# The decay and rate products of a hybrid block in three rounded passes on two row halves

## The chip, the cores and the metric

The kernel runs on all 8 cores of one Trainium2 chip. Each core computes 128 of the 1,024 output rows and needs the 1,024 tokens that end with its own. The metric is the device time of one execution in microseconds, taken on the slowest core; the lower the better.

## What is computed

One block of a streaming encoder in fp32: token mixing, cross-attention into 256 memory tokens, and a SwiGLU layer, each with its norms and a residual sum. The change is in the RWKV-7 branch of the token mixing, which the reference states so:

```python
z = p + (token_shift(p) - p) * shift_mix
r, k, v, zw, za, zg = jnp.split(z, [W, 2 * W, 3 * W, 3 * W + 64, 3 * W + 128], axis=-1)
w_log = -jax.nn.softplus(-(decay_base + jnp.tanh(zw) @ decay_up)) - 0.5
decay = jnp.exp(-jnp.exp(w_log))
a = jax.nn.sigmoid(iclr_base + za @ iclr_up)
g = jax.nn.sigmoid(zg) @ gate_up
...
# state S: S_t = S_{t-1} diag(w_t) - (S_{t-1} kk_t)(kk_t * a_t)^T + v_t k_t^T,  y_t = S_t r_t
```

There are 16 heads of 64 columns, worked on as 8 pairs of 128 columns. zw and za have 64 columns each, and `decay_up` and `iclr_up` are 64 x 1024. The two products with them, `tanh(zw) @ decay_up` and `za @ iclr_up`, are called the up products here.

## The kernel before

The program has three parts: a norm phase, in which x is loaded, normed and transposed; the mixing phase `mix_phase`; and a tail with the last projections, the cross-attention and the SwiGLU layer.

The mixing phase is software-pipelined by hand. It runs through iterations i = 0 to 9 and in each through 18 slots. For every engine a table names what it does in each slot: `PE_MIX` and `PE_NEXT` for TensorE, `ACT_SCAN`, `ACT_ATT`, `ACT_NEXT` and `ACT_FIRST` for ScalarE, `VEC_MIX` and `VEC_FIRST` for VectorE. In iteration i TensorE projects the columns of pair i (the "fill" entries), while the scan and the attention of pair i - 1 and the recurrence over chunks of pair i - 2 run between them ("seq1" to "seq14": one small product on TensorE, then one step `state` on VectorE, L1408, which the next seq needs). The engines run their queues in the written order and wait for each other by semaphores only. `PLACES` gives each product its PSUM banks; `filled` and `emptied` count their use.

Almost all projections are made in three rounded passes: ScalarE writes a copy of weights or activations in the type fp32r (the high part), VectorE or GpSimd subtracts it from the original (the low part), and TensorE sums high x high, high x low and low x high (L878 to L880). GpSimd makes the low parts of the weight blocks (L816), ScalarE their high parts (L1146).

The up products are made otherwise. `lora` (it lies in `mem_k`) holds the 64 channels of zw in partitions 0 to 63 and the 64 of za in partitions 64 to 127, for 1,024 tokens; it is made once, in iteration 0 (steps "l0" and "tanh"). `lup` holds the weights of pair i, 128 x 128, the same two halves one above the other; ScalarE's queue loads it for the next pair behind "up1". The steps "up0" (slot 5; in iteration 0 slot 6) and "up1" (slot 6; 7) make one half of the tokens each, two plain fp32 products of 64 rows, into two banks:

```python
for n in range(2):
    last = mm(banks[n], lup[rows[n], :], lora[rows[n], hs[part]], start=True, stop=True)   # L970
```

ScalarE then applies two sigmoids (L1231, L1232). The triangular inverse of the scan is made on VectorE by "levels" on `a_lanes` and `inverse_lanes` (L1565, L1567). Step "blocks" (slot 11) transposes the result into `inverse_blocks` (T32) and that into `inverse_blocks_T` (TT32), which TensorE reads in the product "D32" of slot 13. Step "A" (slot 1) writes `a_below` (AT) and then `a_lanes` for the next pair.

Of the kernel before, what the change touches and what calls it, by code (L numbers as in the profile page):

```python
# [24 lines left out]
F32 = mybir.dt.float32  # L25
# [328 lines left out]
def hybrid_block(nc, a, out):  # L354
    with ExitStack() as ctx:
# [14 lines left out]
        e.mem_k, e.mem_v = (e.sb(n, [P, SEQ]) for n in ("mem_k", "mem_v"))  # L370
# [40 lines left out]
def norm_phase(e):  # L411

    nc, d = e.nc, e.d
    with ExitStack() as ctx:
# [6 lines left out]
        par_in, rel_in, squared, eps_made, sd_made, rs_made, x_normed, transposed, hi_made, lo_made, ext_made = e.sem(  # L421
            "par_in", "rel_in", "squared", "eps_made", "sd_made", "rs_made", "x_normed", "transposed", "hi_made", "lo_made", "ext_made")
# [6 lines left out]
        def _(sp):  # L429
# [6 lines left out]
            sp.dma_start(ext[:, 511:511 + REL], d["rel_rev"]).then_inc(rel_in, 16)  # L436
# [5 lines left out]
            sp.wait_ge(ext_made, 2)  # L442
# [4 lines left out]
            sp.wait_ge(e.const_in, 16)  # L447

        @block.scalar
        def _(act):  # L450
            nc.scalar.preload_act_table_set(SQRT_SET)

            def root(i):
# [4 lines left out]
                if i == 0:  # L458
                    act.wait_ge(eps_made, 1)
# [26 lines left out]
        def _(vec):  # L486
# [16 lines left out]
            nc.vector.memset(eps[:], EPS).then_inc(eps_made, 1)  # L503
# [6 lines left out]
            vec.wait_ge(rel_in, 16)  # L510
            nc.vector.tensor_copy(ext[:, 0:511], ext[:, 511:512].broadcast_to([2 * PAIRS, 511])).then_inc(ext_made, 1)
            nc.vector.memset(ext[:, 511 + REL:EXT], 0.0).then_inc(ext_made, 1)
# [58 lines left out]
ACT_NEXT = {3: ["k"], 4: ["bias"], 5: ["up0"], 6: ["up1", "sq"], 7: ["v"], 8: ["exps"], 9: ["root"], 11: ["ak"], 12: ["start", "r"], 13: ["am", "aq"], 15: ["split ak"], 17: ["av"]}  # L571
ACT_FIRST = {**ACT_NEXT, 0: ["l0"], 4: ["tanh"], 5: [], 6: ["up0", "sq"], 7: ["up1", "v"], 8: ["bias"], 9: ["exps", "root"]}
# [6 lines left out]
    3: ["seq4", "sums", "levels 2", "seq5", "levels 2"],  # L579
# [14 lines left out]
VEC_FIRST = {0: ["l0"], 4: ["shift k"], 7: ["scan0"], 8: ["scan1", "shift v", "kk"], **{slot: VEC_MIX[slot] for slot in range(11, 17)}}  # L594
# [7 lines left out]
def mix_phase(e, mix):  # L602
# [6 lines left out]
    lora, a = e.mem_k, e.mem_v  # L609
    lup = sb("lora_up", [P, P])  # L610
    om = sb("one_minus", [P, Q_N])
# [253 lines left out]
    def _(pe):  # L865
# [23 lines left out]
        def step(name, i):  # L889
# [75 lines left out]
            elif name in ("up0", "up1"):  # L965
# [3 lines left out]
                for n in range(2):  # L969
                    last = mm(banks[n], lup[rows[n], :], lora[rows[n], hs[part]], start=True, stop=True)  # L970
# [1321 lines left out]
```

## Time and profile before

| | us |
|---|---|
| median of 3 runs | 856.51 |
| lowest and highest run | 856.14, 960.31 |
| the profiled execution | 854.44 |
| its span on the slowest core (core 4) | 852.6 |
| spans of the eight cores | 847.9 to 852.6 |
| granted TensorE clock of the cores | 0.998 to 1.000 |

The span is from the first to the last instruction of a core; what lies around it is 1.8 us. A profile's row for a matmul has its start and a modelled length. Matmuls are pipelined, so the time a product takes from TensorE is read from its start to the start of the next one, not from its length. TensorE has two rows here, PE for matmuls and PEld for weight loads. A plain fp32 product of this kernel leaves two matmul records, a rounded one leaves one.

### The profile page before, as it was taken

To read this page: it belongs to the slowest core of one execution; us is meant where nothing else is said; L and a number is where in the kernel's file an instruction comes from. 1 tells how busy PE (TensorE), PEld (TensorE's weight loads), DVE (VectorE), ACT (ScalarE), POOL (GpSimd) and SP (SyncE) were. 2 spreads that over 40 slices of the span, in tenths; PEclk is the share of its full clock that TensorE was granted. 3 is DMA by queue.
4 is the path that set the end of the run, shared out by engine and by line. 5 is a ranking of instruction groups with operands and counts; after the bars stand their busy time and mean duration, and the time that the engine had idled before them with its cause. 6 is when DMAs were issued, how large, how long until landed. Compare 5 with 4: busy or idle time off the path is not lost. (4 is left out here: it accounts for less than half of the span.)

```text
span 852.6 us, 20179 instructions; the slowest of 8 cores (847.9 to 852.6 us)
## 1 busy us (share of the span) xinstructions
PE 812.7 (95%) x8542; PEld 643.7 (75%) x8542; DVE 583.5 (68%) x1176; ACT 453.4 (53%) x692; POOL 114.6 (13%) x53
## 2 busy tenths in 40 slices
PE   3999999999999999999999999998999999999997
PEld 2778789769768877976986886795465677689975
DVE  3634687577668577757856857764466786389986
ACT  5655562546256346344635544532644366488875
POOL 0123212110311311211131131110006000000000
PEclk9999999999999999999999999999999999999999
DMA  8225222022132231203212122027994299989990
GB/s 262 86 79 166 72 77 88 28 89 88 52 83 68 57 84 54 89 27 91 88 52 79 41 86 76 31 64 207 334 276 174 89 286 331 311 249 326 322 348 34
DMA packets 37800, 116.00 MB, mean 136 GB/s; under 512 B 3888, under 2 KB 5056, under 8 KB 37712
## 3 DMA queue, kind: packets, MB, share of 16 engines
q1 hardware_dynamic: 31138, 101.22, 37.7%
q10 hardware_dynamic: 6574, 13.50, 5.1%
q8 instruction: 68, 1.11, 0.6%
q14 instruction: 20, 0.16, 0.1%
HBM read 114.13 MB, written 5.82 MB: 141 GB/s over the span
## 5 line engine op out<-in xcount | busy, mean ns | idle before, releaser
L878 PE MATMUL banks<-act_hi,w_hi 128*128 128x320 f32 (+1 forms) x484 | 186.1, 384 | 0.9 <-issue 0.6
L880 PE MATMUL banks<-act_hi,w_lo 128*128 128x320 f32 (+1 forms) x484 | 168.8, 349 | 0.0
L879 PE MATMUL banks<-act_lo,w_hi 128*128 128x320 f32 (+1 forms) x484 | 168.6, 348 | 0.0
L816 POOL TENSOR_TENSOR w_lo<-w_raw,w_hi 128x1024 fp32r<-128x1024 f32 x30 | 71.6, 2388 | 422.6 <-ACT w_hi L1146 422.6
L878 PEld LDWEIGHTS banks<-act_hi,w_hi 128*128 128x128 f32 x484 | 90.8, 188 | 27.0 <-issue 15.1
L880 PEld LDWEIGHTS banks<-act_hi,w_lo 128*128 128x128 f32 x484 | 90.9, 188 | 9.9
L879 PEld LDWEIGHTS banks<-act_lo,w_hi 128*128 128x128 f32 x484 | 91.2, 188 | 7.9 <-issue 1.9
L1565 DVE TENSOR_TENSOR lane_products<-a_lanes,inverse_lanes 128x126 f32<-128x126 f32 (+22 forms) x248 | 77.5, 313 | 5.4
L1408 DVE SCALAR_TENSOR_TENSOR state<-banks,chunk_decay,chunk_add 128x64 f32<-128x64 f32 x112 | 31.7, 283 | 70.2 <-PE banks L905 70.1
L1567 DVE TENSOR_TENSOR inverse_lanes<-inverse_lanes,lane_products 128x126 f32<-128x126 f32 (+22 forms) x248 | 63.7, 257 | 8.5
L251 DVE TENSOR_TENSOR unit_lo<-ring,unit_hi 128x704 fp32r<-128x704 f32 (+3 forms) x54 | 49.0, 925 | 6.6 <-ACT unit_hi L242 5.5
L263 PE MATMUL banks<-unit_hi,y_hi 128*128 128x352 f32 (+1 forms) x150 | 51.3, 342 | 2.0 <-DVE unit_lo L251 0.8
L905 PEld LDWEIGHTS banks<-state,chunk_map 64*64 64x64 f32 x416 | 20.2, 131 | 42.6 <-issue 36.6
L265 PE MATMUL banks<-unit_lo,y_hi 128*128 128x352 f32 (+1 forms) x150 | 49.6, 331 | 0.0
L264 PE MATMUL banks<-unit_hi,y_lo 128*128 128x352 f32 (+1 forms) x150 | 49.6, 331 | 0.0
L242 ACT ACTIVATE unit_hi<-ring 128x1024 fp32r<-128x1024 f32 (+1 forms) x44 | 40.3, 923 | 17.1 <-PE banks L281 7.5
L251 DVE TENSOR_TENSOR unit_lo<-tail_more_units,unit_hi 128x704 fp32r<-128x704 f32 (+1 forms) x39 | 38.3, 1014 | 4.7 <-ACT unit_hi L242 4.0
L1256 ACT ACTIVATE att_v<-banks 128x320 f32<-128x320 f32 x16 | 6.1, 435 | 63.2 <-PE banks L880 63.2
L242 ACT ACTIVATE unit_hi<-tail_more_units 128x704 fp32r<-128x704 f32 (+1 forms) x39 | 34.2, 894 | 5.8 <-PE banks L265 4.3
L955 PE MATMUL banks<-h_own,w_raw 128*128 128x129 f32 (+1 forms) x288 | 35.9, 277 | 0.8 <-DVE sig_gate L1403 0.8
L1604 DVE TENSOR_TENSOR row<-row,banks 128x1024 f32<-128x1024 f32 x8 | 9.8, 1221 | 39.1 <-PE banks L905 39.1
L955 PEld LDWEIGHTS banks<-h_own,w_raw 128*128 128x128 f32 x288 | 33.8, 191 | 1.5 <-DVE sig_gate L1403 1.0
(349 smaller groups left out, 1708.2 us busy)
## 6 DMA issues: line engine op xcount, KB each, us to landing
w_raw<-in_wblocks SPq DMA_DIRECT2D x51, 512.0 KB, 4.0
ring<-in_units SPq DMA_DIRECT2D x24, 512.0 KB, 11.6
tail_more_units<-in_ffn_units SPq DMA_DIRECT2D x24, 352.0 KB, 10.9
tail_more_units<-in_units SPq DMA_DIRECT2D x16, 512.0 KB, 17.8
ring<-in_ffn_units SPq DMA_DIRECT2D x22, 352.0 KB, 9.7
ring<-in_mix_units SPq DMA_DIRECT2D x14, 512.0 KB, 13.5
bias<-bias_scratch ACTq DMA_DIRECT2D x8, 640.0 KB, 4.4
bias_scratch<-ext_scratch ACTq DMA_DIRECT2D x7, 640.0 KB
```

Of the source, the lines that this page charges most:

```text
L242: e.nc.scalar.activation(e.u_whi[k % SPLIT_RING][:, 0:width_of(u)], e.units[SLOT_OF[u]][:, 0:width_of(u)], ACT.Copy).then_inc(e.u_high, 1)
L251: made = e.nc.vector.tensor_tensor(e.u_wlo[k % SPLIT_RING][:, part], e.units[SLOT_OF[u]][:, part], e.u_whi[k % SPLIT_RING][:, part].bitcas ...
L263: e.nc.tensor.matmul(to, hi, w_high, start=kt == first, stop=False)
L264: e.nc.tensor.matmul(to, lo, w_high, start=False, stop=False)
L265: last = e.nc.tensor.matmul(to, hi, w_low, start=False, stop=kt == last_kt)
L816: tt(wlo[:, n % SPLITS], loaded(pool, *SPLIT_BLOCKS[n]), whi[:, n % SPLITS].bitcast(F32), ALU.subtract).then_inc(w_lo, 1)
L878: mm(to, w_high[:, kt], e.hi[:, kt, cols], start=kt == 0, stop=False)
L879: mm(to, w_high[:, kt], e.lo[:, kt, cols], start=False, stop=False)
L880: last = mm(to, w_low[:, kt], e.hi[:, kt, cols], start=False, stop=kt == KT - 1)
L955: last = mm(banks[0][:, tokens], w[:, kt], e.h_own[:, kt, tokens], start=kt == 0, stop=kt == KT - 1)
L1565: tt(W, each(A_lane[:, s, s + 1:], pairs), row, ALU.mult).then_inc(inv, 1)
L1567: tt(T_lane[:, s + 1:, 0:pairs], T_lane[:, s + 1:, 0:pairs], W, ALU.subtract).then_inc(inv, 1)
```

## The change

Three edits:

1. The up products are made in three rounded passes. The high part of `lora` is written once by ScalarE (behind tanh) into a tile of its own, its low part by VectorE over `lora` itself. For every pair ScalarE writes the high part of the weights (`up high`, slot 1) and VectorE their low part over `lup` (`up low`, slot 3, behind "sums"). TensorE then makes six products of 64 rows in place of two plain ones, alternating between the two row halves.
2. `inverse_blocks` and `inverse_blocks_T` lie in the memory of `a_lanes`, and step "A" waits for two semaphores more before it writes `a_below` and `a_lanes`.
3. In the norm phase some semaphores are merged to stay within their number: the relative biases and the constants count on one, so that VectorE waits for both before it fills `ext`.

```diff
+        keys = e.arena("mem_k_rows", SEQ)
+        e.mem_k, e.lora_low = e.placed("mem_k", [P, SEQ], keys), e.placed("lora_low", [P, SEQ], keys, F32R)
...
-            vec.wait_ge(rel_in, 16)
+            vec.wait_ge(e.const_in, 32)
...
-ACT_NEXT = {3: ["k"], 4: ["bias"], 5: ["up0"], ...
+ACT_NEXT = {1: ["up high"], 3: ["k"], 4: ["bias"], 5: ["up0"], ...
-    3: ["seq4", "sums", "levels 2", "seq5", "levels 2"],
+    3: ["seq4", "sums", "up low", "levels 2", "seq5", "levels 2"],
-VEC_FIRST = {0: ["l0"], 4: ["shift k"], 7: ["scan0"], ...
+VEC_FIRST = {0: ["l0"], 4: ["shift k", "lora low", "up low"], 7: ["scan0"], ...
...
+    raw_up = nc.sbuf_base
     lup = sb("lora_up", [P, P])
+    lup_low = e.placed("lora_up_low", [P, P], raw_up, F32R)
+    lup_high = sb("lora_up_high", [P, P], F32R)
+    lora_high = sb("lora_high", [P, SEQ], F32R)
...
+    lanes = nc.sbuf_base
     A_lane = sb("a_lanes", [P, B32, B32])
+    T32, TT32 = (e.placed(n, [P, HALF], lanes + k * HALF * 4) for k, n in enumerate(("inverse_blocks", "inverse_blocks_T")))
...
-    T32, TT32 = (sb(n, [P, HALF]) for n in ("inverse_blocks", "inverse_blocks_T"))
...
-                pe.wait_ge(lup_in, 16 * (i + 1))
-                pe.wait_ge(tanh_made, 1)
-                for n in range(2):
-                    last = mm(banks[n], lup[rows[n], :], lora[rows[n], hs[part]], start=True, stop=True)
+                pe.wait_ge(up_lo, i + 2)
+                for w, x in ((lup_high, lora_high), (lup_high, e.lora_low), (lup_low, lora_high)):
+                    for n in range(2):
+                        last = mm(banks[n], w[rows[n], :], x[rows[n], hs[part]], start=(w, x) == (lup_high, lora_high), stop=w is lup_low)
...
+        def high_of_up(i):
+            act.wait_ge(lup_in, 16 * (i + 1))
+            go(lup_high[:], lup[:], ACT.Copy).then_inc(up_hi, 1)
...
-                go(lora[0:N, :], lora[0:N, :], ACT.Tanh).then_inc(tanh_made, 1)
+                go(lora[0:N, :], lora[0:N, :], ACT.Tanh).then_inc(up_hi, 1)
+                act.wait_ge(up_hi, 1)
+                go(lora_high[:], lora[:], ACT.Copy).then_inc(up_hi, 1)
+                high_of_up(i)
                 split_after("k", i)
...
+            elif name == "lora low":
+                vec.wait_ge(up_hi, 2)
+                tt(e.lora_low, lora, lora_high[:].bitcast(F32), ALU.subtract).then_inc(up_lo, 1)
+            elif name == "up low":
+                vec.wait_ge(up_hi, i + 3)
+                tt(lup_low, lup[:], lup_high[:].bitcast(F32), ALU.subtract).then_inc(up_lo, 1)
...
             elif name == "A":
                 vec.wait_ge(a_copied, BLK * i)
+                if i > 1:
+
+                    vec.wait_ge(t_set, 2 * (i - 1))
+                    vec.wait_ge(inv, n)
```

## Rows read from the trace of the kernel before

**Rows 1.** The page's head: the span, and TensorE's busy time.
```profile
span 852.6 us, 20179 instructions; the slowest of 8 cores (847.9 to 852.6 us)
...
PE 812.7 (95%) x8542; PEld 643.7 (75%) x8542; DVE 583.5 (68%) x1176; ACT 453.4 (53%) x692; POOL 114.6 (13%) x53
```

**Rows 2.** Busy time by stage: us, each engine's busy us, granted clock, DMA, GB/s.
```profile
128.00:196.00 68.00, 67.41 (x883) 53.37 (x883) 48.03 (x106) 31.88 (x50) 12.43 (x5) 1.00 0.23 72
...
604.00:650.00 46.00, 45.26 (x351) 24.81 (x350) 27.19 (x79) 21.34 (x37) 6.88 (x4) 1.00 0.90 290
```

**Rows 3.** TensorE's waits, whole span: us in total, times, longest.
```profile
PE banks L905 <- ACT att_v L1256: 4.1, 7, 0.6
```

**Rows 4.** Instruction groups by line and shape: busy us, mean ns | idle before.
```profile
L970 PE MATMUL banks<-mem_k,lora_up 64*128 64x512 f32 x64 | 18.1, 641 | 0.0
...
L976 PE MATMUL banks<-gates,consts 128*128 128x512 f32 x32 | 15.6, 611 | 0.0
```

**Rows 5.** TensorE's timeline around "up0" of pair 3: start us, us, instruction.
```profile
238.98 0.33 PE L905 MATMUL banks<-state,chunk_map 64*64 64x64 f32 x4
...
244.47 1.13 PE L970 MATMUL banks<-mem_k,lora_up 64*128 64x512 f32 x4
245.53 0.50 PE L878 MATMUL banks<-act_hi,w_hi 128*128 128x512 f32 x1
245.87 0.40 PE L879 MATMUL banks<-act_lo,w_hi 128*128 128x512 f32 x1
246.11 0.40 PE L880 MATMUL banks<-act_hi,w_lo 128*128 128x512 f32 x1
246.35 0.40 PE L878 MATMUL banks<-act_hi,w_hi 128*128 128x512 f32 x1
...
246.82 0.39 PE L880 MATMUL banks<-act_hi,w_lo 128*128 128x512 f32 x1
247.13 0.33 PE L905 MATMUL banks<-state,chunk_map 64*64 64x64 f32 x4
```

**Rows 6.** The up product's instructions alone in a short window: PE, then PEld.
```profile
244.40:244.60 0.20, 0.13 (x2) 0.13 (x4) 1.00 0.33 128
```

**Rows 7.** Group of a 128 x 128 copy on ScalarE.
```profile
L1193 ACT ACTIVATE v_own<-banks 128x128 f32<-128x128 f32 x8 | 2.2, 272 | 0.0
```

**Rows 8.** ScalarE's timeline, slots 1 to 3 of iteration 3: [idle before <-releaser].
```profile
235.55 1.55 ACT L1168 ACTIVATE probs<-probs,att_parts 128x640 f32<-128x640 f32 x2 [3.70 <-DVE att_parts L1426]
```

**Rows 9.** VectorE's timeline in iterations 2 and 3.
```profile
216.45 1.89 DVE L1475 TENSOR_TENSOR rt_own<-sig_gate,decay_own 128x128 f32<-128x128 f32 x1
...
235.36 0.15 DVE L1426 RECIPROCAL att_parts<-att_sums 128x2 f32<-128x2 f32 x1
...
237.50 0.28 DVE L1408 SCALAR_TENSOR_TENSOR state<-banks,chunk_decay,chunk_add 128x64 f32<-128x64 f32 x1 [1.06 <-PE banks L905]
...
245.98 0.28 DVE L1408 SCALAR_TENSOR_TENSOR state<-banks,chunk_decay,chunk_add 128x64 f32<-128x64 f32 x1
```

**Rows 10.** GpSimd's timeline in iteration 3.
```profile
241.38 2.38 POOL L816 TENSOR_TENSOR w_lo<-w_raw,w_hi 128x1024 fp32r<-128x1024 f32 x1 [15.92 <-ACT w_hi L1146]
```

**Rows 11.** Pair 0: timelines of ScalarE, VectorE, TensorE; last the weights' DMA.
```profile
50.67 1.06 ACT L1221 ACTIVATE mem_k<-mem_k 64x1024 f32<-64x1024 f32 x1 [0.24 <-DVE mem_k L1399]
...
25.25 1.23 DVE L501 TENSOR_TENSOR w_lo<-w_raw,w_hi 128x1024 fp32r<-128x1024 f32 x1 [0.20 <-ACT w_hi L472]
...
54.49 1.13 PE L970 MATMUL banks<-mem_k,lora_up 64*128 64x512 f32 x4
...
lora_up<-in_lora_up ACTq DMA_DIRECT2D x1, 64.0 KB, 3.9
```

**Rows 12.** Norm phase: VectorE's copy, SyncE's issue, and the landing of constants.
```profile
27.48 0.41 DVE L511 COPY ext<-ext 16x511 f32<-16x511 f32 x1
...
8.11 0.97 SPq L437 DMA_DIRECT2D consts<-in_consts  x1
...
consts<-in_consts SPq DMA_DIRECT2D x1, 425.0 KB, 15.1
```

More of the change, by code:

```diff
@@ L368, in hybrid_block @@
         e.sg = e.sb("gates", [P, 2, D])
-        e.mem_k, e.mem_v = (e.sb(n, [P, SEQ]) for n in ("mem_k", "mem_v"))
+        keys = e.arena("mem_k_rows", SEQ)
+        e.mem_k, e.lora_low = e.placed("mem_k", [P, SEQ], keys), e.placed("lora_low", [P, SEQ], keys, F32R)
+        e.mem_v = e.sb("mem_v", [P, SEQ])
         wide = e.arena("wide", 2 * KT * SEQ)
@@ L420, in norm_phase @@
         x_in = e.tile_then_unit_in
-        par_in, rel_in, squared, eps_made, sd_made, rs_made, x_normed, transposed, hi_made, lo_made, ext_made = e.sem(
-            "par_in", "rel_in", "squared", "eps_made", "sd_made", "rs_made", "x_normed", "transposed", "hi_made", "lo_made", "ext_made")
+        par_in, squared, sd_made, rs_made, x_normed, transposed, hi_made, lo_made, eps_then_ext_made = e.sem(
+            "par_in", "squared", "sd_made", "rs_made", "x_normed", "transposed", "hi_made", "lo_made", "eps_then_ext_made")
         free_banks = (0, 1, 2, 3)
@@ L435, in _ @@
                     sp.dma_start(e.w_raw[:, i - 3], d["wblocks"][i - 3]).then_inc(e.w_in[i - 3], 16)
-            sp.dma_start(ext[:, 511:511 + REL], d["rel_rev"]).then_inc(rel_in, 16)
+            sp.dma_start(ext[:, 511:511 + REL], d["rel_rev"]).then_inc(e.const_in, 16)
             sp.dma_start(e.consts[:, C_LOW:], d["consts"][:, C_LOW:]).then_inc(e.const_in, 16)
@@ L509, in _ @@
             scaled(4)
-            vec.wait_ge(rel_in, 16)
-            nc.vector.tensor_copy(ext[:, 0:511], ext[:, 511:512].broadcast_to([2 * PAIRS, 511])).then_inc(ext_made, 1)
-            nc.vector.memset(ext[:, 511 + REL:EXT], 0.0).then_inc(ext_made, 1)
+            vec.wait_ge(e.const_in, 32)
+            nc.vector.tensor_copy(ext[:, 0:511], ext[:, 511:512].broadcast_to([2 * PAIRS, 511])).then_inc(eps_then_ext_made, 1)
+            nc.vector.memset(ext[:, 511 + REL:EXT], 0.0).then_inc(eps_then_ext_made, 1)
             for i in range(5, NT):
@@ L570 @@
 ACT_ATT = {1: ["exp0", "exp1"], 2: ["scale0", "scale1"], 3: ["avT"], 5: ["pT0"], 6: ["pT1"], 7: ["out"], 8: ["bon"]}
-ACT_NEXT = {3: ["k"], 4: ["bias"], 5: ["up0"], 6: ["up1", "sq"], 7: ["v"], 8: ["exps"], 9: ["root"], 11: ["ak"], 12: ["start", "r"], 13: ["am", "aq"], 15: ["split ak"], 17: ["av"]}
-ACT_FIRST = {**ACT_NEXT, 0: ["l0"], 4: ["tanh"], 5: [], 6: ["up0", "sq"], 7: ["up1", "v"], 8: ["bias"], 9: ["exps", "root"]}
+ACT_NEXT = {1: ["up high"], 3: ["k"], 4: ["bias"], 5: ["up0"], 6: ["up1", "sq"], 7: ["v"], 8: ["exps"], 9: ["root"], 11: ["ak"], 12: ["start", "r"], 13: ["am", "aq"], 15: ["split ak"], 17: ["av"]}
+ACT_FIRST = {**ACT_NEXT, 0: ["l0"], 1: [], 4: ["tanh"], 5: [], 6: ["up0", "sq"], 7: ["up1", "v"], 8: ["bias"], 9: ["exps", "root"]}
 ACT_MEMORY = {0: ["load"], 2: ["squares"], 3: ["root_of_mean"], 4: ["ga"], 5: ["scaled"], 8: ["gb", "mT0", "mT1"], 9: ["l1"], 11: ["l2"], 12: ["y square", "y root"], 13: ["gt"], 14: ["z square", "z root"]}
@@ L593 @@
 }
-VEC_FIRST = {0: ["l0"], 4: ["shift k"], 7: ["scan0"], 8: ["scan1", "shift v", "kk"], **{slot: VEC_MIX[slot] for slot in range(11, 17)}}
+VEC_FIRST = {0: ["l0"], 4: ["shift k", "lora low", "up low"], 7: ["scan0"], 8: ["scan1", "shift v", "kk"], **{slot: VEC_MIX[slot] for slot in range(11, 17)}}
 OF_SCAN = ("rk", "A", "B", "own", "blocks", "X32", "KE", "ownK", "ownQ", "QE", "H")
@@ L1212, in next_pair @@
                 load_start(i)
+            elif name == "up high":
+                high_of_up(i)
             elif name == "l0":
```

12 lines of the change are left out of this document (7 added, 5 removed).

## The prediction

> **What bounds the kernel now.** I read the page's head first, then the engines by stage, then TensorE's waits. TensorE (PE) is busy 812.7 of 852.6 us, and the eight cores end within 4.7 us of each other [rows 1], so no core waits for a slow one. By stage [rows 2]: in a 68 us stretch of the mixing phase (about one head pair) PE is busy 67.41 us at a full granted clock, 2.4 GHz, VectorE (DVE) 48.03, ScalarE (ACT) 31.88, GpSimd (POOL) 12.43. PE's recurring wait is 0.6 us, seven times, for the copy L1256 that frees a bank [rows 3]. So in the phase that the change touches PE's own stream of instructions sets the time. What is taken out of it there should reach the end, since later loads are released by products of PE and move with it.
>
> **The products that change.** L970 makes two 64-row products for one half of the tokens, at 16 places (8 pairs, two halves): 64 matmul records, 18.1 us busy [rows 4]. A plain fp32 product of 512 columns leaves two records, so a place has four. In time [rows 5], the place starts at 244.47 and the next product at 245.53: it holds PE for 1.06 us, and 16 x 1.06 = 17.0 us. First, the two 64-row products run at the same time. Full-height fp32 products (L976) are busy 15.6 us for 16 products, 0.98 us each, so two in turn would be 1.96 us against 1.06 here [rows 4, 5]; and a window on these instructions alone finds two matmuls running within 0.13 us of the place's start [rows 6]. Second, I split the 1.06 us. The rounded full-height products behind the place start at 245.53, 245.87, 246.11 and 246.35 [rows 5]: 0.23 to 0.24 us per 512 columns, except that the first takes 0.34, so 0.11 of it is a weight load that nothing hides after a change of shape. And a 64-row group at 247.13 starts 0.31 after the product at 246.82, 0.08 more than a product's 0.23: the price of the change of shape from the other side. A place is thus 0.11 of first load, two streams (the two records of each product), and about 0.10 to leave: the streams are (1.06 - 0.21) / 2 = 0.43 us each.
>
> **What the new place costs.** Six rounded products, three per row half, issued alternately (upper, lower, upper, and so on). If a pair runs side by side as the plain ones do, a place is 0.11 + 3 x 0.23 + 0.10 = 0.90 us. The gain is 0.16 us per place, 16 x 0.16 = 2.6 us. No row shows a rounded product on 64 rows, so its stream is bounded. Low end of the forecast's gain: 0.24 us per pass (245.87 to 246.11), a place of 0.93 us, gain 2.1 us. High end: half of a plain record's 0.43, 0.21 per pass, a place of 0.84 us, gain 3.5 us. The other side of nothing, a loss, is in the rivals. I take 0.23, since those rows are the same instruction at another height. Three passes of 0.23 for two streams of 0.43, 0.69 for 0.85, is the whole gain; both changes of shape around the place stay.
> The Trainium skill, TensorE: Matmul & The Clock Gate, Part 3, gives 3.07x for four packed row tiles where four would be full. By it, as an estimate, a packed pass takes 0.30 us in place of 0.23, a place 1.11 us, and the change loses 0.8 us. The trace's plain pair shows no such loss against its two streams, so this rule speaks against the change and the rows against the rule; it returns as a rival.
>
> **What is added on other engines.** (a) Per pair, ACT rounds 128x128 weights ("up high", slot 1). A copy of this size is 0.27 us [rows 7]. It sits behind the second exp, and ACT then idles 3.70 us until the scale at 235.55 [rows 8]. Hidden; with no cover 8 x 0.27 = 2.2 us. (b) Per pair, DVE subtracts 128x128 ("up low", slot 3), right behind the reciprocal at 235.36. I take 0.28 us from the state op, a small op with three operands [rows 9]; a copy of the same size on ACT has 0.27. Behind it on DVE wait the levels and then seq5's state. DVE idled 1.06 us before that state at 237.50, and PE wants its result only at 238.98 [rows 9, 5]. So 0.28 vanishes in 1.06. Upper bound: a DVE op that meets POOL at work, the 128x128 L1475 took 1.89 us [rows 9]. POOL has been idle for 15.92 us when it starts at 241.38 [rows 10], so nothing meets it; even 1.89 would pass the idle time by only 0.8 us, and PE's need is 1.2 us behind the state's end at 237.78. (c) The tightest state is the one at 245.98, which ends at 246.26, 0.87 us before seq9 on PE at 247.13, and the first up place lies between its product and seq9. A place shorter by 0.16 leaves 0.71 [rows 9, 5].
> (d) Once, at pair 0: tanh runs on ACT from 50.67 for 1.06 us and today the weight split w_hi follows. Now come a 1024-column rounding (1.06, as tanh, which has the same columns), the weights' rounding (0.27), and on DVE a 128x1024 subtraction (1.23, as L501) and the small one (0.28) [rows 11, 7, 9]. 51.73 + 1.06 + 1.23 + 0.28 = 54.30, plus three handoffs, each at most the 0.24 that tanh waited for its input. PE starts its first up place at 54.49 [rows 11]. The cost is 0 to 0.5 us; I take 0. The weights themselves land 3.9 us after they are asked for at the phase's start [rows 11], before tanh. The w_hi split shifts by 1.06 + 0.27 = 1.3 us, POOL's low part and its h_own sum behind it, and SP's load of the next block, which waits for that low part. The product that takes those weights (ak) comes behind all 48 of v's passes, 11 us of PE at 0.23, and h_own is wanted in slot 12. Hidden; without that cover 1.3 us, once.
> (e) PE's two waits at a place become one. They lie behind running transposes: nothing. (f) DVE's new waits on t_set and inv ahead of AT are for what DVE itself did in the previous pair: met. Where the transposed blocks share a_lanes, PE reads them in slot 13 and a_lanes is written in slot 1 of the next pair, behind products that PE issues later. (g) The merged semaphores: DVE makes ext at 27.48 and now also needs the constants, asked for at 8.11 and landing 15.1 us later, at 23.2 [rows 12]. Covered by 4.3 us; without it, that much could fall on the norm phase.
> Sum: the profiled execution took 854.4 us (span 852.6). 854.4 - 2.6 = 851.8, span 850.0. The median of the runs before is 856.5, 2.1 above that execution, and from it 856.5 - 2.6 = 853.9.
>
> **Rivals.** 1. In turn (the loss). If the rounded passes of the two halves run one after the other, a place is 0.11 + 6 x 0.23 + 0.10 = 1.59 us, +0.53 each, +8.5 us: 865.0. For it: no row has a rounded product below full height. Against it: the same banks and partitions run together in fp32. The change turns into a loss once a pair of passes takes over (1.06 - 0.21) / 3 = 0.28 us.
> 2. Weight loads exposed. If each pass loads its weights only after the pass before it in its own row half, the second and third cost 0.11 more: 0.90 + 0.22 = 1.12 us, +0.06 each, +1.0 us: 857.5. Against it: all four loads of a plain place have begun by 244.60, 0.13 us in [rows 6], while its first matmuls still run, so the second set goes in behind matmuls of its own half. The Trainium skill, TensorE: Matmul & The Clock Gate, Part 3, has it that a load overlaps running matmuls only where the row group differs; by that this rival would come true, and the trace does not agree.
> 3. Side by side, but slower. A pair of passes may take up to twice 0.23. A third more, 0.31, makes a place 1.14 us and +1.3 us: 857.8. Against it: plain pairs show none of it. This is the case of the packing rule above.
> 4. Gain swallowed. PE arrives 0.3 us earlier per pair at waits that others end, or the tail's loads set its end: 856.5. For it: DMA is 0.90 busy at 604 to 650 [rows 2]. Against it: those loads are released by PE's products, and the recurring wait's copy follows PE too.
> 5. Late parts: at pair 0, or on DVE beside POOL. 0.3 to 2 us of the gain go back: 854.2 to 856.
> 6. The change doesn't do what it says: the rounded products run as plain fp32, three pairs of two streams, +1.7 us a place, +27 us: 884.
>
> **How the numbers follow.** Forecast 0.66, its own range 853.0 to 854.4 by the two bounds of a pass. Rival 1 0.08, rival 2 0.07, rival 3 0.04, rival 4 0.10, rival 5 0.04, rival 6 0.01. The range leaves out rivals 1 and 6 (0.09) and reaches from 852.5, a little below the high gain as the median moves more than a profile, to 857.8, rival 3. Two per cent is 17 us, about what a measurement of this kernel can tell from no change; only rival 6 and a disturbed comparison reach it: faster 0.01, within 0.97, slower 0.02.
>
> **What would show it.** In the profile after, 96 matmul records of the up line instead of 64, six to a place, in three pairs 0.21 to 0.24 us apart, and the next product 0.84 to 0.93 us after the place starts. 1.59 says rival 1, three pairs 0.34 apart rival 2, 0.31 rival 3. PE busy per 68 us down by 0.3 with the span; the same busy loss with new idle time says rival 4. The first place still starts at 54.5. The forecast is wrong if a pair takes more than 0.28 us, or if PE's idle time grows by what its busy time loses.

## The result, and the profile after

The kernel after takes 852.78 us (median of 6 runs) against 856.33 us for the one before (6 runs): a ratio of 0.9964, 95% interval 0.9947 to 0.9981. Two later comparisons give 0.9975 (0.9962 to 0.9988) and 0.9976 (0.9965 to 0.9988). The change saves about 2 to 3 us of 856: real, but within 2%. In some executions of either kernel, one of the six of each here, one die runs at a lower granted clock and ends later; the ratios leave these out, the medians don't. Its profiled execution took 852.54 us, with a span of 850.8.

The head of the page of the kernel after, to be read against [rows 1]:

```profile
span 850.8 us, 20267 instructions; the slowest of 8 cores (845.4 to 850.8 us)
...
PE 810.6 (95%) x8574; PEld 646.7 (76%) x8574; DVE 587.9 (69%) x1185; ACT 456.1 (54%) x701; POOL 114.5 (13%) x53
```

TensorE has 32 records more and is busy 2.1 us less; the span is 1.8 us shorter. ScalarE and VectorE gained 2.7 and 4.4 us of work, and none of it shows in the span.

The window of [rows 2] in the kernel after (same columns):

```profile
128.00:196.00 68.00, 67.41 (x889) 54.03 (x888) 48.22 (x112) 33.08 (x51) 12.42 (x5) 1.00 0.24 72
```

TensorE's waits in it, as in [rows 3]:

```profile
PE banks L913 <- ACT att_v L1273: 4.1, 7, 0.6
```

TensorE is as full as before, at a granted clock of 1.00 (2.4 GHz), and six more instructions fit into the same 68 us. Its recurring wait is the old one to the tenth: no new one took its place.

The groups of the changed line in the kernel after, against [rows 4]:

```profile
L978 PE MATMUL banks<-lora_high,lora_up_high 64*128 64x512 f32 x32 | 8.0, 495 | 0.0
L978 PE MATMUL banks<-lora_high,lora_up_low 64*128 64x512 f32 x32 | 6.3, 391 | 0.0
L978 PE MATMUL banks<-lora_low,lora_up_high 64*128 64x512 f32 x32 | 6.3, 391 | 0.0
```

These are 96 records, busy 20.6 us, where 64 records were busy 18.1. Read as a price, that line says that the change costs 2.5 us. The busy time of pipelined matmuls overlaps (x32 of 391 ns, yet a pair leaves every 231 ns), so the price has to be read from starts. The timeline of the kernel after around the same place, pair 3's "up0", against [rows 5]; the last three lines are the weight loads (PEld):

```profile
242.51 0.50 PE L978 MATMUL banks<-lora_high,lora_up_high 64*128 64x512 f32 x2
242.85 0.39 PE L978 MATMUL banks<-lora_low,lora_up_high 64*128 64x512 f32 x2
243.08 0.40 PE L978 MATMUL banks<-lora_high,lora_up_low 64*128 64x512 f32 x2
243.41 0.50 PE L886 MATMUL banks<-act_hi,w_hi 128*128 128x512 f32 x1
...
242.51 0.19 PEld L978 LDWEIGHTS banks<-lora_high,lora_up_high 64*128 64x128 f32 x2 [0.17 <-issue]
242.62 0.19 PEld L978 LDWEIGHTS banks<-lora_low,lora_up_high 64*128 64x128 f32 x2
242.85 0.19 PEld L978 LDWEIGHTS banks<-lora_high,lora_up_low 64*128 64x128 f32 x2
```

The place starts at 242.51 and the next product at 243.41: 0.90 us, 891 to 898 ns over all places and cores by the trace's nanoseconds, where it held TensorE for 1.06. The three pairs start 0.34 and 0.23 apart. The third pair's weights load at 242.85, exactly while the second pair runs on the same row halves.

Where the gain went is read from the starts of the 16 places on each core, as differences from one to the next (worked out from the records' start times, median of the eight cores, us). "Within" is from up0 to up1 of a pair, "between" from up1 to the next pair's up0; the columns run in order of time, and the last is the sum up to the last record of the last place. The rows from the third on belong to the experiments below.

| kernel | pair 0 within | 0 to 1 | pair 1 within | 1 to 2 | pairs 2 to 7 within | between them | 5 to 6 alone | sum |
|---|---|---|---|---|---|---|---|---|
| before | 4.020 | 45.143 | 4.553 | 64.582 | 5.462 | 66.171 | 66.171 | 482.50 |
| after | 3.840 | 45.172 | 4.387 | 64.532 | 5.296 | 66.034 | 66.038 | 480.46 |
| halves_in_turn | 3.847 | 45.196 | 4.393 | 64.506 | 5.302 | 66.037 | 66.044 | 480.52 |
| same_half | 4.527 | 45.886 | 5.093 | 65.279 | 5.980 | 66.706 | 66.700 | 491.45 |
| two_passes | 3.613 | 44.923 | 4.154 | 64.182 | 5.053 | 65.780 | 65.773 | 476.41 |
| late_first | 3.845 | 45.172 | 4.387 | 64.499 | 5.296 | 66.031 | 66.037 | 480.45 |
| shifted_queue | 5.432 | 44.966 | 4.387 | 64.506 | 5.296 | 66.031 | 66.038 | 481.84 |
| shifted_behind | 3.840 | 44.919 | 4.387 | 64.542 | 5.296 | 66.037 | 66.280 | 480.46 |
| up_behind_seq | 3.837 | 44.606 | 5.038 | 64.315 | 5.092 | 65.822 | 65.824 | 478.08 |
| up_behind_seq2 | 3.840 | 45.156 | 4.387 | 63.804 | 5.092 | 65.822 | 65.832 | 477.46 |

Each difference spans one place, so each should fall by 0.166. The "within" ones do, within a nanosecond (pair 0's by 0.180). The "between" ones of pairs 2 to 7 fall by 0.137, the one from pair 1 to 2 by 0.05, and the one from pair 0 to 1 rises by 0.03. So 2.0 us are saved up to that last record and 0.17 behind it (from there to the first product of the gate stage that reads `ring`, L922, 49.02 before, 48.85 after), 2.2 us in all. Whole executions scatter by more than that outside the places. In the kernel after, the first place starts 52.2 to 55.7 us in, by the core. The gate stage takes 34.2 us on at least half of the cores of every kernel here, and up to 38.1 in the kernel after. The 38.1 is on core 1, the slowest of its profile, where a load comes late, and the granted clock is then 1.2 GHz for 3.4 us:

```profile
PE banks L922 <- DMA ring<-in_mix_units: 2.4, 1, 2.4
```

So 1.8 us between the two profiled spans isn't the size of the saving either; the 2.2 us of the starts is the better measure.

### The profile page after: what moved, and what is told of

Its sections match the earlier page's. It is cut to its first block and busy times, and to the rows that moved or that the text cites. A ratio compares the mean times of both kernels' runs of the same rounds, so it can differ in the third digit from the quotient of the medians.

```text
span 850.8 us, 20267 instructions; the slowest of 8 cores (845.4 to 850.8 us)
## 1 busy us (share of the span) xinstructions
PE 810.6 (95%) x8574; PEld 646.7 (76%) x8574; DVE 587.9 (69%) x1185; ACT 456.1 (54%) x701; POOL 114.5 (13%) x53
## 5 line engine op out<-in xcount | busy, mean ns | idle before, releaser
L886 PE MATMUL banks<-act_hi,w_hi 128*128 128x320 f32 (+1 forms) x484 | 186.2, 385 | 1.1 <-issue 0.8
L886 PEld LDWEIGHTS banks<-act_hi,w_hi 128*128 128x128 f32 x484 | 90.8, 188 | 21.7 <-issue 9.9
L913 PEld LDWEIGHTS banks<-state,chunk_map 64*64 64x64 f32 x416 | 20.3, 132 | 43.0 <-issue 37.1
L242 ACT ACTIVATE unit_hi<-tail_more_units 128x704 fp32r<-128x704 f32 (+1 forms) x39 | 34.2, 894 | 5.8 <-PE banks L265 4.3
```

What stands on the lines that cost most here:

```text
L242: e.nc.scalar.activation(e.u_whi[k % SPLIT_RING][:, 0:width_of(u)], e.units[SLOT_OF[u]][:, 0:width_of(u)], ACT.Copy).then_inc(e.u_high, 1)
L886: mm(to, w_high[:, kt], e.hi[:, kt, cols], start=kt == 0, stop=False)
```

## Experiments

### Does the gain come from the product, and does it repeat?

The first is the kernel after once more. The second keeps the new layout, the merged semaphores and the shared places, but makes the up product in plain fp32 again, without the roundings and subtractions:

```diff
# plain_up
-                pe.wait_ge(up_lo, i + 2)
-                for w, x in ((lup_high, lora_high), (lup_high, e.lora_low), (lup_low, lora_high)):
-                    for n in range(2):
-                        last = mm(banks[n], w[rows[n], :], x[rows[n], hs[part]], ...)
+                pe.wait_ge(lup_in, 16 * (i + 1))
+                pe.wait_ge(up_hi, 1)
+                for n in range(2):
+                    last = mm(banks[n], lup[rows[n], :], lora[rows[n], hs[part]], start=True, stop=True)
```

> The changed kernel once more, on one chip with the three below. Theory (side by side, 0.90 us a place, 16 places): 0.16 x 16 = 2.6 us under the kernel before, a ratio of 0.997. Each place takes 0.89 to 0.90 us. If the 3.5 us of the first comparison were more than this, the memory and semaphore edits or an earlier start would have a share, and the ratio would stay near 0.996.

> The changed kernel with plain fp32 up products again, and without the roundings and subtractions made for them; the shared memory of the inverse, its waits and the merged semaphores stay. Theory: the products are the whole gain, so this kernel is the time of before (ratio 1.000, places of 1.06 us). Rival (layout and semaphores carry a part): it keeps 0.5 to 1 us of the gain, ratio 0.999 or less.

The kernel after: 853.92 against 855.64, 0.9975 (0.9962 to 0.9988). Plain products in the new layout: 856.15, 1.0005 (0.9995 to 1.0015), and its starts sum to 482.53 where before has 482.50. So layout and semaphores show no effect (0.03 us in the starts; the ratio alone would leave room for 1.3 us), and the gain is the product's.

The kernel after once more, on the chip that long_low2, shifted_queue and up_behind_seq2 (below) ran on:

> The changed kernel as the measure for the three kernels beside it on one chip. Between the starts of its first and last up place 479.9 us, ratio to before 0.9975 as in the run 'again'.

852.37 against 854.74, 0.9976 (0.9965 to 0.9988): the same gain as in the first repeat.

### What lets two halves run side by side?

```diff
# halves_in_turn
-                for w, x in ((lup_high, lora_high), (lup_high, e.lora_low), (lup_low, lora_high)):
-                    for n in range(2):
+                for n in range(2):
+                    for w, x in ((lup_high, lora_high), (lup_high, e.lora_low), (lup_low, lora_high)):
# same_half: both products from the upper half's rows
-                        last = mm(banks[n], w[rows[n], :], x[rows[n], hs[part]], ...)
+                        last = mm(banks[n], w[rows[0], :], x[rows[0], hs[part]], ...)
```

> The changed kernel with the six rounded passes in another order: three of the upper rows, then three of the lower. Theory A (TensorE starts matmuls in the written order, a matmul waits only for its own row half): starts at 0, 0.23, 0.46 for the upper, 0.46, 0.69, 0.92 for the lower, a place of 0.11 + 5 x 0.23 + 0.10 = 1.36 us, 0.46 x 16 = 7.4 us over the changed kernel, ratio to before about 1.006. Theory B (TensorE runs the two row halves as two queues): 0.90 us and the time of the changed kernel. Theory C (nothing overlaps in this order): 1.59 us, ratio 1.010. In the plain kernel the records of a place started as pairs although the two products were written one behind the other, which speaks for B or for a split of the instruction that the order hides.

> The changed kernel with all six passes of a place on the upper row half (the rate is computed from the decay's rows, so its outputs are another function; the work is the same). This takes the side-by-side away and keeps all else. Theory: a place of 0.11 + 6 x 0.23 + 0.10 = 1.59 us, 0.69 x 16 = 11 us over the changed kernel and 8.5 us over the kernel before, ratio about 1.010. Rival (the passes would also overlap within one half, or the halves never overlapped and the passes are just short): 0.9 us and no change.

With same_half the second head's rows of the up product are left out (both banks get the upper half's). TensorE's timeline of the first, around the same place:

```profile
242.44 0.50 PE L978 MATMUL banks<-lora_high,lora_up_high 64*128 64x512 f32 x2
242.78 0.40 PE L978 MATMUL banks<-lora_low,lora_up_high 64*128 64x512 f32 x2
243.01 0.40 PE L978 MATMUL banks<-lora_high,lora_up_low 64*128 64x512 f32 x2
243.34 0.50 PE L886 MATMUL banks<-act_hi,w_hi 128*128 128x512 f32 x1
```

and of the second:

```profile
246.35 0.72 PE L978 MATMUL banks<-lora_high,lora_up_high 64*128 64x512 f32 x2
246.91 0.62 PE L978 MATMUL banks<-lora_low,lora_up_high 64*128 64x512 f32 x2
247.38 0.63 PE L978 MATMUL banks<-lora_high,lora_up_low 64*128 64x512 f32 x2
247.94 0.51 PE L886 MATMUL banks<-act_hi,w_hi 128*128 128x512 f32 x1
```

halves_in_turn: 853.23 us, 0.9970 (0.996 to 0.998), a place of 895 to 904 ns. Although the program issues three products of the upper half before the first of the lower one, the records still come in twos of equal kind (x2): the starts are 0, 10, 335, 345 ns and so on. The order in which the halves are written does not matter; the lower half's product overtakes two that were written ahead of it. same_half: 865.8 us, 1.0112 (1.0091 to 1.0132), a place of 1,587 ns with starts 335, 235, 233, 236, 224 and 323 ns apart. Six passes in one row half go in turn, each 0.23, and none of them shows an exposed weight load after the first. That is rival 1's price and place (1.59 us, +8.5 us forecast; +9.0 between the starts). The row half alone decides between 0.90 and 1.59. A row half is half of TensorE's rows and the partitions that feed them; these runs change both together.

### Does time taken out of TensorE reach the end, and is the other work hidden?

two_passes leaves out the product of the weights' high part with the activations' low part. long_low2 puts a VectorE reduction of 1024 columns ahead of each later pair's "up low". (long_low, the same question with a subtraction into a tile of its own, gave no time: SBUF has no room for one more tile.)

```diff
# two_passes
-                for w, x in ((lup_high, lora_high), (lup_high, e.lora_low), (lup_low, lora_high)):
+                for w, x in ((lup_high, lora_high), (lup_low, lora_high)):
# long_low2, ahead of "up low", i >= 1
+                vec.wait_ge(up_lo, i + 1)
+                nc.vector.reduce_sum(mem_st[:, 0:4], lora_high[:].bitcast(F32).rearrange("p (a b) -> p a b", b=256), AX.X)
```

> Leaves out one of the three passes of the up products (weights high x activations low), so its decay and rate are less exact; all else stays. It prices one pair of passes and asks whether TensorE's time reaches the end one to one. Theory: a place of 0.11 + 2 x 0.23 + 0.10 = 0.67 us, 0.23 x 16 = 3.7 us under the changed kernel, ratio to before about 0.993. Rival (gain swallowed by other waits): places get shorter, the time does not, ratio 0.996 to 0.997.

> The changed kernel with a needless VectorE sum over 128x1024 elements (about 1.1 us) ahead of 'up low' in slot 3 of pairs 1 to 7. Theory (VectorE's work there is hidden by its 1.06 us of idle time before the next state and by TensorE's 1.19 us behind it): the time of the changed kernel within 0.3 us, no new line in TensorE's waits, the idle time before the state gone. Rival (work added to VectorE comes back in part): up to 7 x 1.1 = 7.7 us, ratio to the changed kernel up to 1.009.

TensorE's timeline of two_passes:

```profile
241.61 0.50 PE L978 MATMUL banks<-lora_high,lora_up_high 64*128 64x512 f32 x2
241.95 0.40 PE L978 MATMUL banks<-lora_high,lora_up_low 64*128 64x512 f32 x2
242.27 0.50 PE L886 MATMUL banks<-act_hi,w_hi 128*128 128x512 f32 x1
```

847.94 us, 0.9915 (0.9901 to 0.9929); places of 660 to 665 ns, 0.232 less each. The starts sum to 4.0 us less than in the kernel after, a little more than 16 x 0.232 = 3.7: every stretch of TensorE's stream that is cut reaches the end of the phase, and the "between" differences fall by 0.25 each rather than by 0.23. The ratio is 0.0060 below that of the kernel after, 5 us of 855; the two intervals leave room for the 4.0. Rival 4, the gain swallowed by waits of others, is gone.

VectorE's timeline of long_low2:

```profile
233.37 1.20 DVE L1458 TENSOR_REDUCE mem_stats<-lora_high 128x4 f32<-128x1024 f32 x1
234.49 0.28 DVE L1460 TENSOR_TENSOR lora_up_low<-lora_up,lora_up_high 128x128 fp32r<-128x128 f32 x1
235.62 0.28 DVE L1425 SCALAR_TENSOR_TENSOR state<-banks,chunk_decay,chunk_add 128x64 f32<-128x64 f32 x1
```

and of the kernel after, for the same place in VectorE's order:

```profile
233.47 0.27 DVE L1457 TENSOR_TENSOR lora_up_low<-lora_up,lora_up_high 128x128 fp32r<-128x128 f32 x1
...
235.54 0.28 DVE L1425 SCALAR_TENSOR_TENSOR state<-banks,chunk_decay,chunk_add 128x64 f32<-128x64 f32 x1 [0.86 <-PE banks L913]
```

With the change alone, VectorE still idles 0.86 us ahead of that state ([rows 9] had 1.06). A further 1.2 us of work uses that idle time up, and the state follows without any, 0.25 us later behind the first place than in the kernel after. TensorE wants it later still, and the time is 851.85, 0.9969 (0.9957 to 0.9981), as without it. The small subtraction is hidden with four times its size to spare.

### Pair 0: the only place where the new parts can be late

late_first makes the 1024-column rounding twice (the waits behind it count one more). shifted_queue puts 19 further waits, all met as soon as the first is, into VectorE's queue ahead of "lora low"; shifted_behind puts the same 19 behind "up low", in pair 0.

```diff
# late_first
                 go(lora_high[:], lora[:], ACT.Copy).then_inc(up_hi, 1)
+                act.wait_ge(up_hi, 2)
+                go(lora_high[:], lora[:], ACT.Copy).then_inc(up_hi, 1)
# shifted_queue, at "lora low"
-                vec.wait_ge(up_hi, 2)
+                for _ in range(20):
+                    vec.wait_ge(up_hi, 2)
# shifted_behind, behind "up low"
+                for _ in range(0 if i else 19):
+                    vec.wait_ge(up_hi, 3)
```

> The changed kernel with the rounding of the activations made twice in iteration 0, one behind the other (1.06 us and a handoff more ahead of the first place). In the changed kernel the last low part ends 0.23 us before TensorE starts its first place. Theory (that 0.23 us is all the cover there is): the first place starts 0.8 to 0.9 us late and waits for the low part, and everything behind it moves by as much. Rival (TensorE is held back anyway later in iteration 0, by the 0.80 us wait behind the product aq): the loss is gone before pair 1's places.

> The changed kernel with 19 more waits that are already met in VectorE's queue, ahead of the subtraction 'lora low' of iteration 0, where VectorE idles. It asks where 0.2 us of the gain at pair 0 went: between its second and third place TensorE takes 45.19 us, the plain kernels 45.15, though 0.16 should have been saved; in the changed kernel VectorE starts bt (L1479) 0.49 us after the op before it, in both plain ones 0.27 us, with no wait named. Theory A (the position of this op in VectorE's queue is at fault, as where instructions are fetched): with the queue shifted the 0.49 returns to 0.27 and the stretch is 44.98 us. Theory B (it comes from the work that the change adds to pair 0): it stays at 0.49.

> The changed kernel with the same 19 met waits in VectorE's queue as 'shifted_queue', but behind 'up low' of iteration 0, where VectorE waits for the scan anyway. In 'shifted_queue' they made 'lora low' 1.0 us late, 'up low' began after GpSimd's w_lo and took 2.43 us instead of 0.28, and TensorE idled 2.84 us and then ran at 1.2 GHz for a while. Theory (that meeting of the two engines is the whole loss of 5 to 6 us, and the position in the queue alone only mends the 0.2 us at bt): first place unwaited, bt 0.27 us behind the op before it, the stretch from the second to the third place 44.95 us, time 0.2 us under the changed kernel, ratio to before 0.997. Rival (a longer queue costs by itself): ratio above 1.000.

First the kernel after itself, pair 0, timelines of ScalarE, VectorE and GpSimd, and TensorE's first place:

```profile
50.57 1.06 ACT L1237 ACTIVATE lora_high<-mem_k 128x1024 fp32r<-128x1024 f32 x1
...
51.66 1.23 DVE L1454 TENSOR_TENSOR lora_low<-mem_k,lora_high 128x1024 fp32r<-128x1024 f32 x1 [0.90 <-ACT lora_high L1237]
52.80 0.28 DVE L1457 TENSOR_TENSOR lora_up_low<-lora_up,lora_up_high 128x128 fp32r<-128x128 f32 x1
...
52.86 2.47 POOL L824 TENSOR_TENSOR w_lo<-w_raw,w_hi 128x1024 fp32r<-128x1024 f32 x1 [20.00 <-ACT w_hi L1154]
...
53.32 0.50 PE L978 MATMUL banks<-lora_high,lora_up_high 64*128 64x512 f32 x2
```

The last part ends at 53.08 and TensorE starts the place at 53.32 with no idle time: a cover of 0.24 us. And the small subtraction begins 0.06 us before GpSimd's pass over the block's low part, on every core. late_first shows the cover's edge, in TensorE's waits:

```profile
PE banks L978 <- DVE lora_up_low L1459: 0.9, 1, 0.9
```

The first place comes 0.92 us later, counted from v's first product (the first L886 on `first_v_hi`; 6.45 against 5.53), though at least the 1.06 of a second rounding were added: part of the cover was spare. The split w_hi stands behind the added rounding on ScalarE, so GpSimd's pass moves by the same amount and the small subtraction still slips in ahead of it:

```profile
54.44 0.29 DVE L1459 TENSOR_TENSOR lora_up_low<-lora_up,lora_up_high 128x128 fp32r<-128x128 f32 x1
...
54.49 2.49 POOL L824 TENSOR_TENSOR w_lo<-w_raw,w_hi 128x1024 fp32r<-128x1024 f32 x1 [21.05 <-ACT w_hi L1154]
```

Every later difference in the table is that of the kernel after, so the 0.92 us is carried whole to the last place. There is one execution, 854.29 us beside a before of 855.42: too few to see a microsecond in the time.

shifted_queue was meant to ask only about the queue, and showed more. VectorE and GpSimd, then TensorE, on core 0:

```profile
52.16 1.23 DVE L1455 TENSOR_TENSOR lora_low<-mem_k,lora_high 128x1024 fp32r<-128x1024 f32 x1 [1.85 <-ACT lora_up_high L1165]
53.30 2.43 DVE L1458 TENSOR_TENSOR lora_up_low<-lora_up,lora_up_high 128x128 fp32r<-128x128 f32 x1
...
52.41 3.18 POOL L824 TENSOR_TENSOR w_lo<-w_raw,w_hi 128x1024 fp32r<-128x1024 f32 x1 [19.97 <-ACT w_hi L1154]
...
55.78 0.79 PE L978 MATMUL banks<-lora_high,lora_up_high 64*128 64x512 f32 x2 [2.84 <-DVE lora_up_low L1458]
56.38 0.63 PE L978 MATMUL banks<-lora_low,lora_up_high 64*128 64x512 f32 x2
56.80 0.63 PE L978 MATMUL banks<-lora_high,lora_up_low 64*128 64x512 f32 x2
57.36 0.79 PE L886 MATMUL banks<-act_hi,first_v_hi 128*128 128x512 f32 x1
```

and its windows (columns as in [rows 2]):

```profile
54.00:57.00 3.00, 1.22 (x6) 0.83 (x6) 1.73 (x1) 0.00 (x0) 3.00 (x2) 0.75 0.15 29
57.00:60.00 3.00, 3.00 (x12) 2.17 (x9) 1.23 (x1) 2.31 (x3) 0.98 (x1) 0.68 0.37 146
```

The 19 waits made "lora low" 1.0 us late (4.8 us behind v's first product instead of 3.9), while GpSimd's pass stands where it stood (5.1). Now the small subtraction falls into GpSimd's pass and takes 2.43 us in place of 0.28. TensorE idles 2.84 us. On this core its granted clock falls to the lower level, 1.2 GHz, 0.26 us before it resumes, and stays there for 3.4 us by the clock's records: passes 0.42 apart, a place of 1.58 us. All eight cores idle alike (2.84 to 2.88 us), but not all pay alike. On two the clock doesn't fall, and pair 0's stretch from up0 to up1 is 3.84 us as in the kernel after. On four it is low for 3.4 us, and the stretch is 5.25 to 5.44; on two for 6.8 us, and it is 6.54 and 6.69. The first place is 2.9 us late (8.45 against 5.53), the low clock costs up to 2.9 more, 1.6 in the median, and the kernel takes 857.57, 1.0042 (1.0026 to 1.0058): one microsecond at the wrong moment turns the gain into a loss.

The question it asks is answered in the second column of the table: from pair 0 to 1, 45.17 in the kernel after, where 44.98 was due. VectorE's timeline there, of the kernel after:

```profile
72.03 0.35 DVE L1420 SCALAR_TENSOR_TENSOR sig_gate<-banks,consts,sig_gate 128x128 f32<-128x128 f32 x1 [1.59 <-ACT sig_gate L1269]
72.53 1.23 DVE L1479 TENSOR_TENSOR bt<-gates,mem_v 128x1024 f32<-128x1024 f32 x1
```

and of shifted_behind:

```profile
72.04 0.35 DVE L1420 SCALAR_TENSOR_TENSOR sig_gate<-banks,consts,sig_gate 128x128 f32<-128x128 f32 x1 [1.60 <-ACT sig_gate L1269]
72.31 1.22 DVE L1481 TENSOR_TENSOR bt<-gates,mem_v 128x1024 f32<-128x1024 f32 x1
```

In the kernel after, bt starts 0.49 us behind the start of the op ahead of it, and no wait is named; so it does (0.48 to 0.50) on every core of every kernel that has the two subtractions without the 19 waits. Before, with plain_up, and with the 19 waits in either place it is 0.27 on every core. With them the stretch takes 44.97 and 44.92. So the 0.2 us hangs on how many instructions stand ahead of bt in VectorE's queue and on no operand of it. shifted_behind wins 0.25 there; its sum is still 480.46 and its ratio 0.9972 (0.9954 to 0.9989), as its median from pair 5 to 6 is 0.24 longer (66.28 against 66.04). Nothing ties that to the 19 waits. On four of its cores TensorE stops for 0.2 to 0.7 us within the products of `a_blocks` (L913) at about 419 us, with no wait named, and so it does on one core of the kernel after and on three each of again and again2. The cause of neither gap was measured (the fetching of instructions would fit).

### Is there a better version?

A change of shape costs at both sides of a place. Here the up products stand behind the 64-row products of the sequence (seq8, seq10) and ahead of the transposes, which then border on full-height products: one change of shape less. The second version keeps the old order in pair 1, whose up1 waited 0.6 us for ScalarE in the first.

```diff
# up_behind_seq
-    5: ["seq8", "pT0", "up0", "fill0", "seq9", "fill1"],
-    6: ["seq10", "pT1", "up1", "fill0", "seq11", "fill1"],
+    5: ["seq8", "up0", "pT0", "fill0", "seq9", "fill1"],
+    6: ["seq10", "up1", "pT1", "fill0", "seq11", "fill1"],
# up_behind_seq2, in addition
+    if i == 1 and slot in (5, 6):
+        mix = [mix[0], mix[2], mix[1], *mix[3:]]
```

> The changed kernel with the up products moved ahead of the transposes pT0 and pT1, straight behind seq8 and seq10, whose groups are 64 rows high too (pairs 1 to 7, 14 places). Today each place is entered from full-height transposes (0.09 us over their own 0.11) and left to full height (0.09). Theory A (only the height of the row groups counts, 64x64 to 64x128 is free): the exit of the seq and the entry of the place both fall away, 0.19 us x 14 = 2.6 us under the changed kernel. Theory B (every change of shape costs 0.09): the transposes now border on full-height products, one change less, 0.09 x 14 = 1.3 us. Rival (the order of the queues matters more: the transposes' copy on ScalarE comes 0.9 us later): no gain.

> As 'up_behind_seq' (the up products straight behind seq8 and seq10), but pair 1 keeps the old order: there no seq runs, and 'up1' waited 0.70 us for ScalarE, which copies the transposes first. Theory: that wait goes, 0.7 us under 'up_behind_seq', 2.5 us under the changed kernel, ratio to before 0.994. Rival (the wait only hid another one behind it): the same as 'up_behind_seq', 0.995.

TensorE's timeline of the second version, pair 3:

```profile
240.63 0.33 PE L916 MATMUL banks<-state,chunk_map 64*64 64x64 f32 x4
240.89 0.50 PE L981 MATMUL banks<-lora_high,lora_up_high 64*128 64x512 f32 x2
241.22 0.40 PE L981 MATMUL banks<-lora_low,lora_up_high 64*128 64x512 f32 x2
241.46 0.40 PE L981 MATMUL banks<-lora_high,lora_up_low 64*128 64x512 f32 x2
241.79 0.77 PE L1008 MATMUL banks<-consts,probs 128*128 128x128 f32 x5
242.31 0.47 PE L889 MATMUL banks<-act_hi,w_hi 128*128 128x512 f32 x1
```

851.57 us against 855.42, 0.9950 (0.9936 to 0.9964), for the first version, and 850.10 against 854.74, 0.9943 (0.9929 to 0.9956), for the second. Within and between pairs 2 to 7 each difference falls by a further 0.20 to 0.21 us. That is the size of theory A for another reason than A's. Going from the 64x64 products to the 64x128 ones isn't free: the second pair starts 0.33 us behind the first, as behind the transposes, and the place is no shorter (0.90 from 240.89 to 241.79). What goes is one change of shape, as theory B counts, but at 0.20 and not 0.09. In the kernel after, TensorE starts the place 0.20 us behind the last transpose, 0.09 over a transpose's own 0.11, and the first pass behind the shape's change carries 0.10 to 0.11 more; here transposes and projections are of one shape, and neither is paid between them.

In the first version pair 1's within is 0.65 longer for the wait; the second has it back. The sums of these two rows flatter them, since the transposes of the last place now lie behind it: 49.33 us from its last record to the gate stage in place of 48.85. Counted to the gate stage, the second version is 2.5 us under the kernel after and 0.6 under the first. It is the best version here; the intervals of the two ratios overlap.

## Why the prediction came out as it did

**What bounds the kernel.** Right. TensorE's stream sets the time of the mixing phase: two_passes and same_half move the end by what they take from or add to it, long_low2's work beside it moves nothing.

**The size of a place.** Forecast 0.90 us from 0.11 + 3 x 0.23 + 0.10; measured 0.891 to 0.898. The terms hold as well: 0.332 to the second pair, 0.231 to the third, 0.323 to the next product. The saving of a place is 0.166 where 0.16 was forecast, so 16 places are 2.65 us. A figure beside the sum was misread: 1.96 us for two full-height fp32 products in turn (L976) is busy time. In the trace of before their records start 0.43 us apart (0.51 from the first to the second), so two take about 1.8. The conclusion, that the 64-row products run at the same time in 1.06, stands.

**How much of it arrives.** Here the sum missed: it took 16 x 0.16 = 2.6 with no loss, and 2.2 arrive (16 x 0.166 less the losses that follow). The terms that were put at nothing and weren't: 0.2 us from pair 0 to 1, where (d) was taken as 0 for the lateness of parts, while the loss came from bt, an operation that no step had looked at; 0.12 from pair 1 to 2; 0.03 in each of five later "between" stretches, 0.14 in all. Only the first was followed to an instruction. The other two stay open.

**The total.** 853.9 forecast; 852.78 in the first comparison, 853.92 and 852.37 in the later ones, with before at 856.33, 855.64 and 854.74. The first median fell by 3.5 us, more than the 2.2 in the starts. The starts and the two other ratios speak for 2.2 (0.9975 and 0.9976 of 855 are 2.1 us), and both lie inside the first ratio's interval. That 852.8 lies 1.1 us under the forecast, though less than the forecast gain arrives, is luck of the draw of six runs; the range had left room for it.

**(a), (b), (c), slack of the other engines.** Right. ScalarE rounds the weights behind the second exp and still idles 3.49 us until the scale, where [rows 8] had 3.70:

```profile
233.59 1.55 ACT L1180 ACTIVATE probs<-probs,att_parts 128x640 f32<-128x640 f32 x2 [3.49 <-DVE att_parts L1443]
```

VectorE's subtraction takes 0.27 us in 1.06 of idle time and leaves 0.86. For (c), the tightest state ends 0.71 us before its product, as forecast. With the earlier places of up_behind_seq2 TensorE's recurring wait is still 4.1 us in seven times, and no new wait for a state stands beside it (0.4 us once, as before the change).

**(d), pair 0.** No lateness, as forecast, but with less room than a forecast of "0 to 0.5" suggests, and for a reason that step didn't see. It reckoned with durations of engines alone. GpSimd's pass moved by the 1.3 us that the step itself worked out, and so came to start 0.06 us behind the small subtraction. The upper bound of (b), 1.89 us for such an op beside GpSimd, belonged in (d): shifted_queue paid it, 2.43 us, and with it a clock at 1.2 GHz on six of eight cores. The step failed in what it left out, and it cost nothing by 0.06 us.

**(e), (f), (g) and the layout.** plain_up has the new layout, the waits of (f) and the merged semaphores of (g), with the products as before: 1.0005. It has two waits at a place again, so it says nothing of (e). As for that one, a place starts 0.20 us behind the last transpose before and after the change.

**Rival 1, in turn.** Fell, for 0.90 us; same_half shows that its price was right (1.59) and what would have brought it: both products in one row half. halves_in_turn shows that the order of issue, which the forecast named beside it ("issued alternately"), is no condition.

**Rival 2, weight loads exposed.** Fell: the load at 242.85 runs while the pair at 242.85 runs on the same row halves, and same_half has a pass every 0.23 us in one half. By the rule of the Trainium skill, TensorE: Matmul & The Clock Gate, Part 3, that a load overlaps only where the row group differs, a place would be 1.12; these rows don't agree.

**Rival 3, side by side but slower.** Fell: a pair takes 0.231, a single full-height pass 0.23. Two row halves give the full factor of two (with 0.21 for the changes of shape taken off, 0.68 us against 1.38 for the same six passes). The 3.07x that the Trainium skill, TensorE: Matmul & The Clock Gate, Part 3, gives for four packed row tiles would, as an estimate, have made the place 1.11; with two row halves these rows don't agree.

**Rivals 4, 5 and 6.** 4 fell with two_passes. 5 is in place only in part: no late part, 0.2 us at pair 0 from the queue. 6 fell: 96 records.

**A test that was badly put.** The prediction said that TensorE would be busy 0.3 us less per 68 us. In a window of fixed length it is busy 67.41 before and after, since the next work moves up; what shows the saving there is the count of instructions (883 to 889), and in the whole span the 2.1 us.

## What to carry to other kernels

Price a place in a full engine's stream by the distance from its start to the next work's start, never by the busy time of its group: here the group's busy time rose by 2.5 us while the 16 places became shorter by 2.65 in all. Rounded passes instead of plain fp32 win on half-height products too, three passes for two streams, as long as neighbours use different row halves; and what stands beside such a place in the order (which shape before, which behind) is worth as much as the passes themselves: 0.2 us a place against 0.17. Where a new part must be ready at a certain point, look at which engine's long operation will start at that moment once everything has shifted: the margin that counts may be that one and not the visible idle time.

## What the runs showed of the hardware that was not expected

- The lower row half's products start 10 ns behind the upper half's even when they are written behind three of them (halves_in_turn, 0.90 us a place): the two halves behave as two queues.
- A 128 x 128 subtraction on VectorE takes 0.28 us alone and 2.43 beside GpSimd's pass of 3.18 us (itself 2.47 in the kernel after).
- The same idle time of 2.84 to 2.88 us on TensorE brought 3.4 us at 1.2 GHz on four cores, 6.8 us on two and none on two (shifted_queue), with passes of 0.42 us in place of 0.23: 0, about 1.6 or up to 2.9 us on top of the wait.
- 0.2 us in VectorE's stream appear and vanish with the number of instructions ahead, with no wait named: 0.49 against 0.27 us from the start of the op ahead to that of bt, alike on all eight cores.
- A change of shape between a 64 x 64 and a 64 x 128 product costs as much as one to full height: in up_behind_seq2 the up products start 0.15 us behind the last seq product, as the transposes do in the kernel after, and the second pair follows after 0.33 where 0.23 is the pace.
- The price of a change of shape to or from full height, about 0.2 us, is paid in two parts: 0.09 ahead of the first product of the new shape, and 0.10 to 0.11 ahead of the second one (transposes, place and the projections behind it, in the kernel after).
